# A decoder layer on one core: attention visits of TensorE joined, squares summed on VectorE first, and buffers laid at multiples of 2048 bytes

### What does this kernel compute?

```python
h = rms_norm(x, pre_g); z = h @ w_in                       # 1024 -> 24 x 128
u = cc * ch;  y_conv = cb * conv3(u) * silu(cz)
y_swa = softmax_with_sink(q k^T / 8 - alibi, window 128) @ v * silu(sz)
mk, mv = rms_norm(mem) @ w_mk, rms_norm(mem) @ w_mv        # 256 memory tokens
y_mem = softmax(mq mk^T / 8) @ mv * silu(mz)
y = x + rms_norm(concat(y_conv, y_swa, y_mem) @ w_out, post_g)
```

### Which lines change?

- The transposes of both attentions are one visit (`ATT_T`), at the step where the memory's were; the transposes of V are part of the first of them in a quarter, into free columns of banks `pa[0]` and `pa[1]`. The spread for the next quarter goes to the visit of the values of the last block, with its diagonals, means and waits ahead accordingly; the memory's values go to bank `pa[3]` in place of `pa[4]`.
- VectorE adds the eight slices of squares to one, and 2 one-column products take the place of 32.
- A pad of 896 bytes ahead of `h_hi`, and `y_s` (1024 bytes) moved behind the weights, lay `h`, `y` and the weight slots at multiples of 2048 bytes. `diag` has a place of its own.
- Dummy products at the start: 12 + 5 in place of 8 + 9.

```diff
--- before.py
+++ after.py
@@ -201,14 +201,13 @@
 
 
 ATT_S = {(q, i): (27, 45, 61, 77)[i] + (16 if q == 0 else 0) for q in range(NQ) for i in range(NBLK)}
-SW_T = {key: s + 8 for key, s in ATT_S.items()}
-MM_T = {key: s + 9 for key, s in ATT_S.items()}
+ATT_T = {key: s + 9 for key, s in ATT_S.items()}
 ATT_V = {key: s + 13 for key, s in ATT_S.items()}
 SM_S, SM_T, SM_V, SM_O = 10, 16, 19, 22
 
 M_AT = 17
 
-WARM = 9
+WARM = 5
 ROWS_AT = 5
 
 
@@ -255,6 +254,8 @@
             return [sem(n) for n in names.split()]
 
         TH = TP + NS
+
+        sb("edge", [P, 224])
 
         h_hi = sb("h_hi", [P, KT * TX], F32R)
         h_at = nc.sbuf_base
@@ -282,12 +283,12 @@
         pt_s, ptn_s, mpt_s = early("pt_s", [P, P]), early("ptn_s", [TG, P]), early("mpt_s", [P, 2, P])
         o_s = early("o_s", [P, 3 * P])
 
-        y_s = sb("y_s", [P, KT, NS])
         w_raw = [sb(f"w_raw{s}", [P, D]) for s in range(RAW)]
         w_hi = [sb(f"w_hi{s}", [P, D], F32R) for s in range(WS)]
         w_lo = [sb(f"w_lo{s}", [P, D], F32R) for s in range(WS)]
 
         q_sb = sb("q_sb", [P, G, TP])
+        y_s = sb("y_s", [P, KT, NS])
         mq_sb = sb("mq_sb", [P, 2, TP])
         k_sb = sb("k_sb", [P, W + TP])
         v_sb = sb("v_sb", [P, 1 + NBLK, NKV, HD])
@@ -326,9 +327,8 @@
         gate_s = sb("gate_s", [P, 5, NS])
 
         x_row = sb("x_row", [P, D])
-        tanh_at = nc.sbuf_base
         tanh_t = sb("tanh_t", [P, 2, TP])
-        diag = at_("diag", [P, TH], tanh_at)
+        diag = sb("diag", [P, TH])
 
         sp_r, sp_r2 = sb("sp_r", [P, TH]), sb("sp_r2", [P, TH])
         z_t = sb("z_t", [P, 2, TX - 2 * P])
@@ -365,7 +365,8 @@
         ident_loaded, gain_loaded, const_loaded, post_loaded = sems("ident_loaded gain_loaded const_loaded post_loaded")
         first_loaded = {b: sem(f"first_loaded{b}") for b in range(N_FIRST, 7)}
         row_loaded, res_loaded, xs_loaded, mt_loaded = sems("row_loaded res_loaded xs_loaded mt_loaded")
-        ones_set, x_squares, x_sums, first_his, xts_loaded = sems("ones_set x_squares x_sums first_his xts_loaded")
+        ones_set, x_squares, x_added, x_sums, first_his, xts_loaded = sems(
+            "ones_set x_squares x_added x_sums first_his xts_loaded")
         w0_loaded, w_pieces, k_split, kept, gated = sems("w0_loaded w_pieces k_split kept gated")
         xt_loaded = [sem(f"xt_loaded{i}") for i in range(8)]
         w_loaded = [sem(f"w_loaded{s}") for s in range(RAW)]
@@ -665,23 +666,14 @@
                 mm(pa[2][:, 0:2], quarters_of[:], o_parts[:, NBLK, :], True, True).then_inc(s_sums, 1)
 
             def nat_turn(q):
-                if q == SAMPLE_OUT + 1:
-
-                    pe.wait_ge(s_mean, 1)
                 wait_used(pe, (q, "V0", len(chunks(q)) - 1))
+
+                pe.wait_ge(sw_max, 3 * NBLK * q + 3)
+                for b in range(NBLK):
+                    last = pe.transpose(pa[b // 2][:, (2 + b % 2) * P:(3 + b % 2) * P], v_raw[:, b * P:(b + 1) * P], ident[:])
                 if q == 0:
-
-                    wait_used(pe, (0, "Q0", 1))
-                if q:
-
-                    pe.wait_ge(free_dve, FREE_DVE[q - 1, "O0", out_blocks(q - 1) - 1])
-                for b in range(NBLK):
-                    last = pe.transpose(pa[2][:, b * P:(b + 1) * P], v_raw[:, b * P:(b + 1) * P], ident[:])
-                if q == 0:
-
-                    pe.wait_ge(kept, 1)
                     for g in range(2):
-                        last = pe.transpose(pa[3][0:TG, g * P:(g + 1) * P], v_raw[:, TP + g * TG:TP + (g + 1) * TG],
+                        last = pe.transpose(pa[2][0:TG, (2 + g) * P:(3 + g) * P], v_raw[:, TP + g * TG:TP + (g + 1) * TG],
                                             ident[:])
                 last.then_inc(nat_turned, 1)
 
@@ -732,7 +724,9 @@
             def swa_scores(q, i):
                 if i == 0:
                     wait_used(pe, (q, "Q2", len(chunks(q)) - 1))
-                    pe.wait_ge(nat_out, q + 1)
+                    if q == SAMPLE_OUT + 1:
+
+                        pe.wait_ge(s_mean, 1)
                     if q:
 
                         pe.wait_ge(free_dve, FREE_DVE[q - 1, "O1", out_blocks(q - 1) - 1])
@@ -763,6 +757,8 @@
 
             def swa_values(q, i):
                 pe.wait_ge(sw_pt, 3 * (NBLK * q + i + 1))
+                if i == 0:
+                    pe.wait_ge(nat_out, q + 1)
                 for kt in range(2):
                     for kv in range(NKV):
                         last = mm(pa[1][HALF_OF[kv], 0:G * P], v_sb[:, i + kt, kv, :],
@@ -805,7 +801,7 @@
                 for kt in range(2):
                     for hh in range(2):
                         a = (2 * p + hh) * HD
-                        last = mm(pa[4][HALF_OF[hh], 0:2 * P], mv_sb[:, kt, a:a + HD],
+                        last = mm(pa[3][HALF_OF[hh], 0:2 * P], mv_sb[:, kt, a:a + HD],
                                   mpt[:, hh, kt, :, :].rearrange("p a b -> p (a b)"), kt == 0, kt == 1)
                 last.then_inc(mm_pv, 1)
 
@@ -857,11 +853,9 @@
 
             def first_sums():
 
+                pe.wait_ge(x_added, 1)
                 for b in range(2):
-                    for k in range(KT):
-                        if b == 0 and k % 2 == 0:
-                            pe.wait_ge(x_squares, k // 2 + 1)
-                        last = mm(pa[4][:, b:b + 1], x_sq[:, k, b * P:(b + 1) * P], ones[:, 0:1], k == 0, k == KT - 1)
+                    last = mm(pa[4][:, b:b + 1], x_sq[:, 0, b * P:(b + 1) * P], ones[:, 0:1], True, True)
                 last.then_inc(x_sums, 1)
 
             def project_mem(name, part):
@@ -886,7 +880,6 @@
                     half, b = int(name[2]), part // 2
                     if half == 0 and part == 0:
                         pe.wait_ge(kept, 2)
-                        pe.wait_ge(nat_out, 1)
                     rows = slice(b * P, (b + 1) * P)
                     for kk in (2 * (part % 2), 2 * (part % 2) + 1):
                         k = 4 * half + kk
@@ -923,7 +916,7 @@
                     if b < 3:
                         pe.wait_ge(sw_y32, NBLK * (q + 1))
                     elif b == 3:
-                        pe.wait_ge(mm_pt, 2 * NBLK * (q + 1))
+                        pe.wait_ge(mm_y32, NBLK * (q + 1))
                     else:
                         wait_bank(pe, (q, "O0", b))
                 elif first:
@@ -948,7 +941,7 @@
                 last.then_inc(proj_done, 1)
 
             pe.wait_ge(ones_set, 1)
-            for a in range(2):
+            for a in range(3):
                 for c in range(4):
 
                     mm(pa[a][:, c * P:(c + 1) * P], ones[:], ones[:], True, True)
@@ -974,8 +967,6 @@
                             spread_rstd(1, 0, NM, 0, 3)
                         if s == 0 and q == SAMPLE_OUT + 1:
                             sample_sums()
-                        if s == 9 and q or s == 21 and q == 0:
-                            nat_turn(q)
                         if q in (1, 2):
                             if s == SM_S:
                                 sample_scores(q)
@@ -989,9 +980,13 @@
                             if s == ATT_V[q, i]:
                                 swa_values(q, i)
                                 mem_values(q, i)
-                            if s == SW_T[q, i]:
+                                if i == NBLK - 1 and q + 1 < NQ:
+
+                                    spread_rstd(4, 0, TP, 0, 3 + q + 1)
+                            if s == ATT_T[q, i]:
+                                if i == 0:
+                                    nat_turn(q)
                                 swa_turn(q, i)
-                            if s == MM_T[q, i]:
                                 mem_turn(q, i)
                             if s == ATT_S[q, i]:
                                 swa_scores(q, i)
@@ -1009,10 +1004,6 @@
                     for o, kp in enumerate(KPS):
                         for b in range(out_blocks(q)):
                             out_tile(q, half, kp, b)
-                        if half == 0 and o == 0 and q + 1 < NQ:
-
-                            pe.wait_ge(mm_y32, NBLK * (q + 1))
-                            spread_rstd(4, 0, TP, 0, 3 + q + 1)
 
         @block.scalar
         def _(act):
@@ -1093,12 +1084,16 @@
 
             def values(q):
                 act.wait_ge(nat_turned, q + 1)
+
+                act.wait_ge(sw_pt, 3 * NBLK * q + 3)
                 if q:
                     act.wait_ge(carried, q)
                 if q == 0:
                     for g in range(2):
-                        copy(vn_t[g][:], pa[3][0:TG, g * P:(g + 1) * P])
-                copy(v_sb[:, 1:1 + NBLK, :, :].rearrange("p b v d -> p (b v d)"), pa[2][:]).then_inc(nat_out, 1)
+                        copy(vn_t[g][:], pa[2][0:TG, (2 + g) * P:(3 + g) * P])
+                for a in range(2):
+                    last = copy(v_sb[:, 1 + 2 * a:3 + 2 * a, :, :].rearrange("p b v d -> p (b v d)"), pa[a][:, 2 * P:4 * P])
```

(22 more changed lines are left out.)

### What did one profiled run look like?

How to read it: one execution, slowest core, us unless ns; L and a number is a source line. 1 busy time by engine, 2 the same in 40 slices (tenths; PEclk the granted TensorE clock), 3 DMA queues, 4 the chain that set the end, 5 groups by cost and what they waited for, 6 DMA issues and landing times.

```text
span 870.9 us, 13723 instructions
## 1 busy us (share of the span) xinstructions
PE 861.3 (99%) x5228; PEld 709.9 (82%) x5228; DVE 470.8 (54%) x1007; ACT 243.9 (28%) x672; POOL 601.1 (69%) x809
## 2 busy tenths in 40 slices
PE   8999999999999999999999999999999999999997
PEld 8999999998887877777887778777777887787785
DVE  4346688867252527864624346775444053687514
ACT  5433223312121441331311323332121133133111
POOL 4699666439968757727979756653787985776771
PEclk9999999999999999999999999999999999999999
DMA  9457322208357222213646432220543632222242
GB/s 321 177 187 235 103 69 74 74 6 305 126 174 261 98 97 97 73 49 109 256 163 227 171 115 97 65 81 13 181 155 118 232 113 80 73 73 73 58 161 96
DMA packets 38641, 114.01 MB, mean 131 GB/s; under 512 B 6000, under 2 KB 12400, under 8 KB 38160
## 3 DMA queue, kind: packets, MB, share of 16 engines
q1 hardware_dynamic: 37856, 112.02, 37.2%
q10 hardware_dynamic: 720, 1.12, 0.4%
HBM read 103.89 MB, written 10.25 MB: 131 GB/s over the span
## 4 chain that ended last, share of the span: by engine, by line
PE 87%; issue 7%; POOL 4%; DMA 1%; DVE 0%; ACT 0%; SPq 0%; DVEq 0%; POOLq 0%; ACTq 0%
PE pj L646 62%; PE pa L646 22%; POOL w_lo L599 2%; PE pa L798 1%; POOL w_hi L596 1%; PE pa L761 1%; DMA w_raw<-in_weights 1%; POOL rstd L617 1%; PE pa L679 0%; ACT diag L1020 0%; SPq L451 0%; POOL w_lo L611 0%; DVE o_nat L1618 0%; DVEq L244 0%; PE pa L729 0%
## 5 line engine op out<-in xcount | busy, mean ns | idle before, releaser
L599 POOL TENSOR_TENSOR w_lo<-w_raw,w_hi 128x256 fp32r<-128x256 f32 x516 | 411.0, 827 | 10.8
L646 PE MATMUL pj<-h_hi,w_hi 128*128 128x512 f32 (+2 forms) x936 | 337.4, 361 | 2.7 <-POOL w_lo L611 1.7
L646 PE MATMUL pj<-h_hi,w_lo 128*128 128x512 f32 (+2 forms) x936 | 328.6, 351 | 0.0
L646 PE MATMUL pj<-h_lo,w_hi 128*128 128x512 f32 (+2 forms) x936 | 328.0, 350 | 0.0
L596 POOL TENSOR_SCALAR w_hi<-w_raw 128x512 fp32r<-128x512 f32 x258 | 170.1, 677 | 149.7 <-PE pj L646 130.4
L646 PEld LDWEIGHTS pj<-h_hi,w_hi 128*128 128x128 f32 x936 | 176.4, 188 | 39.5 <-issue 17.1
L646 PEld LDWEIGHTS pj<-h_hi,w_lo 128*128 128x128 f32 x936 | 176.4, 188 | 23.5
L646 PEld LDWEIGHTS pj<-h_lo,w_hi 128*128 128x128 f32 x936 | 176.7, 189 | 20.6
L646 PE MATMUL pa<-w_hi,y_hi 128*128 128x512 f32 x160 | 63.8, 398 | 0.0
L646 PE MATMUL pa<-w_lo,y_hi 128*128 128x512 f32 x160 | 62.4, 390 | 0.0
L646 PE MATMUL pa<-w_hi,y_lo 128*128 128x512 f32 x160 | 62.3, 389 | 0.0
(11 more groups left out here) (216 smaller groups left out, 1062.5 us busy)
## 6 DMA issues: line engine op xcount, KB each, us to landing
w_raw<-in_weights SPq DMA_DIRECT2D x130, 512.0 KB, 3.5
res<-in_x_prompt SPq DMA_DIRECT2D x16, 512.0 KB, 7.8
out_y_prompt<-o_nat SPq DMA_DIRECT2D x15, 512.0 KB, 5.9
x_row<-in_x_prompt SPq DMA_DIRECT2D x12, 512.0 KB, 3.8
x_t<-in_xt SPq DMA_DIRECT2D x12, 512.0 KB, 7.2
mkt_s<-in_mkt SPq DMA_DIRECT2D x2, 1024.0 KB, 5.2
memv_c<-in_cache_mv SPq DMA_DIRECT2D x4, 512.0 KB, 6.9
x_t<-in_xt SPq DMA_DIRECT2D x6, 256.0 KB, 9.4
```

What stands on the lines that cost most here:

```text
L599: last = pool.tensor_tensor(w_lo[slot][:, part], raw[:, part], w_hi[slot][:, part].bitcast(F32), ALU.subtract)
L646: return pe.matmul(out, lhsT, rhs, start=start, stop=stop)
```

### How long did it take before?

| | |
|---|---|
| median of 3 runs | 873.94 us (872.87 to 874.16) |
| the profiled execution's own time | 872.73 us |
| its span | 870.9 us |
| mean granted TensorE clock | 0.998 |
| TensorE busy, products | 861.3 us (99%), 5228 of them |
| TensorE busy, weight loads | 709.9 us (82%) |
| GpSimd busy | 601.1 us (69%) |
| VectorE busy | 470.8 us (54%) |
| ScalarE busy | 243.9 us (28%) |
| moved by DMA | 114.01 MB, mean 131 GB/s |

### What was expected?

TensorE was taken to bound the kernel almost everywhere, busy 861.3 of 870.9 us. Start 3.1, clock 1.5 and switches 2.0 us sum to 6.6: 873.9 - 6.6 = 867.3 us, range 863.5 to 870.8.

### What happened to the run time?

About level: a run takes 0.29% less time than it did.

The kernel after takes 871.57 us (median of 17 runs, 870.52 to 872.36), the kernel before 874.16 us (17 runs, 872.54 to 875.82): a ratio of 0.9971, 95% interval 0.9965 to 0.9978, 2.6 us less.

A forecast was written before the change was run, and what follows sets the result against it.

The forecast's parts named there:

- the start: Beginning of TensorE's sequence, the largest term: 3.1 us from fewer one-column products, plus 1.5 us from the clock.
- The thin products at the start: 32 one-column products summing squares, some 3.5 us of TensorE's sequence; two remain, about 0.4 us, so about 3.1 us go.
- The clock: Behind the one-column products the granted clock falls to 0.50, then 0.76; the fall was to go with them: 1.5 us.
- VectorE's additions do not hold up TensorE: At the start, four additions of squares were to end near 18.5 us, before the one-column products' 19.5 us.
- The switches: First product after each transpose visit holds 0.31 us, not 0.23; 23 x 0.08 = 1.8 us, perhaps 2.2; 2.0 in the sum.
- The earlier spread: Three spreads joined to attention visits, counted only as three of the 23 switches saved, 0.08 us each.
- The addresses: Alignment of buffers given nothing: projections already run at one even pitch from unaligned places.
- The rival that they stretch every wide product by 4 ns: New alignment of h and weight streams stretches 2,496 wide products, adding 10 us: 877 us; slower was given 0.06.
- the milder rival: At the start, four additions ahead of h's low parts make TensorE wait, leaving 870 us; no chance of its own given.

### Why was the prediction right in its direction and wrong in its size?

Forecast were 867.3 us and 6.6 us of gain; 871.57 us and 2.6 us were measured. The main cause of the gain is the shorter start: with the squares summed on VectorE and nothing else changed, the kernel took 870.23 us, 3.7 us under the kernel before beside it. The main cause of the shortfall is twofold: joining TensorE's visits to the attention, forecast at 2.0 us with the moved spread, is worth next to nothing (0.3 us, alone), and spreading the next quarter's 1/rms earlier, which the forecast gave no cost, costs some 2 us (with it put back where it was, the kernel took 869.26 us, 2.3 less; set against the kernel before timed beside each, 1.7 less). The rest is a third term, the start, which gave 3.6 us in the traces where 4.6 were forecast.

- **The thin products at the start: right.** The products of one column that sum the squares were to shorten TensorE's sequence by 3.1 us; the distance between the wide products on either side of them fell from 3.61 to 0.48 us, by 3.13.
- **The clock: right.** The granted clock, 0.50 from 24 to 26 us in the kernel before (the level of 1.2 GHz), behind 3.5 us of one-column products, is now 1.00 (2.4 GHz). Fourteen products of 288 columns that stood 0.24 us apart stand 0.13 apart: 1.5 us, as forecast. The fall is in both traces with the squares summed as before and in none of the six with the short sum.
- **VectorE's additions do not hold up TensorE: right as said, but a price was left out.** They end at 17.1 us, before the 18.5 that was forecast, and the thin products begin at 20.6. While they run, GpSimd's splits of the third tile stretch: a difference of high and raw part takes 1.05 us instead of 0.79, and TensorE waits for the pieces. It reaches the thin products 1.1 us later, 0.3 of it from before the first addition. Of 4.6 us the start keeps 3.6. This is read from two traces and not from a run that takes the stretch away, and the start differs between executions: with the visits joined and the squares as before it came 0.9 us later too, behind a clock of 0.50 from 12 to 14 us. That the medians stand 2.6 us apart and the traces of before and after only 1.2 may come from there; this stays open.
- **The switches: the step that failed.** The prediction took the distance from the first wide product behind a visit to the next, 0.31 us where 0.23 is usual, as 0.08 us of switching that each of 23 visits costs. But the last transpose of a visit stands only 0.03 us ahead of that wide product, where transposes stand 0.109 us apart: the 0.08 us is the last transpose's own time, shown one place later, and it is paid in any visit. Six and eight transposes apart took 0.58 + 0.79 us with 0.08 behind each, 1.53 us in all; fourteen together take 1.45 with 0.08 behind, the same 1.53. With the joined visits alone, 20 visits fewer, the kernel took 873.24 us against 873.5, and 0.4 us went in its trace.
- **The earlier spread: its cost not priced at all.** The prediction counted it as three switches saved. It does remove three waits of TensorE for the split of the last convolution tile, 0.54 to 0.59 us each, since GpSimd has its means sooner. But it puts two waits of 1.46 us into the last block's transposes, in the second and third quarter, and one of 0.47 us ahead of them in the first. ScalarE, whose work is in fixed order, stood 5.1 us for the 1/rms of the next quarter, which GpSimd computes as a power, with the last block's exponentials behind it; with the diagonals behind the exponentials the kernel took 869.62 us, 2.0 less than the kernel after. And GpSimd, no longer stopped, splits weights while VectorE normalises, and all but the first of the operations that take 0.41 us in the kernel before take 0.72 to 0.87. With GpSimd held until the normalisation is done as well, they took 0.40 to 0.43 us, both waits were gone, and the kernel took 867.89 us. Of each 1.46 us the order on ScalarE was 0.49 and GpSimd's splits 0.97.
- **The addresses: right.** The 2048-byte places were to bring nothing, and do: with the old addresses 871.77 us, and wide products of 390 ns in both. The rival that they stretch every wide product by 4 ns, for 877 us, did not come. Nor did TensorE wait for the low parts of h behind the additions, the milder rival; it waited for GpSimd's splits.
- **Open.** At the third projection tile of the fourth quarter TensorE waits for a split weight tile, 1.1 us in the trace of the kernel after and 1.1 us with the squares alone, between 0.2 and 1.3 us in the traces of the other kernels whose squares VectorE sums, and not at all in the two traces with the old start. It gives back a part of the start's gain. In the trace of the kernel after GpSimd had stood 3.61 us for a load of weights before it; no run shows what sets its length.
- **The whole in one trace.** The kernel after is 3.6 us ahead behind the start. It loses 0.47, twice 1.46 and 1.0 us at the waits named, gains 1.7 us by the three waits removed and some 0.3 by the joined visits, and ends 1.2 us ahead.

GpSimd and VectorE slow each other in both directions here. The Trainium skill, page "SBUF — State Buffer", section "SBUF: two separate sides", states that the two share a pair of ports as an exclusive lock, taken by a VectorE operation with two inputs in SBUF against a GpSimd operation that reads SBUF, and that whichever starts first has the pair for its whole instruction while the other is blocked. The traces agree: VectorE's two-input sum went from 0.41 us up to 0.88 us beside GpSimd's splits of 0.8 us, and back to 0.40 us with the splits held. The splits at the start that went from 0.79 to 1.05 us beside the additions fit the same from the other side.

### What carries over to other kernels?

Price a visit of small products by the distance between starts over the whole visit, from the last wide product before it to the second behind it, never by the first gap behind it: the last small product's time is hidden there. When an operation moves ahead in a program, look at what stands behind it on every in-order engine it touches, and at what the engine that was waiting for it will do with its freedom: an idle GpSimd beside VectorE's two-input work may be worth more than one that is early. If several parts are changed together, time each alone, for here one part brought 3.7 us and the whole 2.6.

### What did the runs show that was not expected?

Holding GpSimd idle for 10.5 us, twice, took 0.97 us off each of TensorE's two late visits and made the kernel 1.3 to 1.7 us faster (869.62 to 867.89 us by the times), although GpSimd is the second busiest engine at 70%. And a joined visit of fourteen float32 transposes costs what two visits of six and eight cost, to 0.01 us.
